# Gathering every expert's query row and value row by transfers of their own

### What is the reference?

```python
def block(xb):
    qh = (xb @ w_q).reshape(PEER_BLOCK, PEER_HEADS, 2, PEER_DK // 2)
    sc = jnp.einsum('thpd,hpnd->thpn', qh, subkeys).astype(jnp.float32)
    s1, i1 = lax.top_k(sc[:, :, 0], PEER_TOPK)
    s2, i2 = lax.top_k(sc[:, :, 1], PEER_TOPK)
    comb = (s1[..., :, None] + s2[..., None, :]).reshape(PEER_BLOCK, PEER_HEADS, PEER_TOPK * PEER_TOPK)
    top, pos = lax.top_k(comb, PEER_TOPK)
    e = (take(i1, pos // PEER_TOPK) * N_KEYS + take(i2, pos % PEER_TOPK))
    gate = jax.nn.softmax(top, axis=-1)
    act = jnp.einsum('thkd,td->thk', u_tab[e], xb).astype(jnp.float32)
    hid = (gate * jax.nn.gelu(act, approximate=False)).astype(xb.dtype)
    return jnp.einsum('thk,thkd->td', hid, v_tab[e])
```

### Which lines change?

Every step issues two indirect transfers of 4 KB rows into the two halves of its buffer, from the same table seen as twice as many rows of half the length. Each half has a ring of semaphores: VectorE waits for u's and TensorE for v's. VectorE writes two lists of indices (2e and 2e+1) in place of one. The last two steps keep the order u, u, v, v, but their u transfers are issued inside the loop.

```diff
@@ GpSimd
+            def half_row(part, j):
+                nc.gpsimd.indirect_dma_start(
+                    row[j % RING][:, part * D:(part + 1) * D], None, ins["uv"].rearrange("e (h d) -> (e h) d", h=2),
+                    bass.IndirectOffsetOnAxis(ap=expert[:, part, j:j + 1], axis=0)).then_inc((s_u, s_v)[part][j % RING], 16)
+
             for j in range(PAIRS):
                 if j == 0:
                     pool.wait_ge(*ps.is_full(("wq", 0, 1)))
                 if j < 3 or j % FOUND == 0:
-                    pool.wait_ge(s_idx, j + 1 if j < 2 else j // FOUND * FOUND + FOUND)
+                    pool.wait_ge(s_idx, 2 * (j + 1 if j < 2 else j // FOUND * FOUND + FOUND))
...
                 elif j >= RING:
                     pool.wait_ge(s_val, j - RING + 1)
+                half_row(0, j)
                 if j < PAIRS - PARTED:
-                    nc.gpsimd.indirect_dma_start(row[j % RING][:], None, ins["uv"], bass.IndirectOffsetOnAxis(
-                        ap=expert[:, j:j + 1], axis=0)).then_inc(s_row[j % RING], 16)
-
-            pool.wait_ge(s_last_idx, 2)
-            for part in range(2):
-                for k in range(PARTED):
-                    j = PAIRS - PARTED + k
-                    nc.gpsimd.indirect_dma_start(
-                        row[j % RING][:, part * D:(part + 1) * D], None, ins["uv"].rearrange("e (h d) -> (e h) d", h=2),
-                        bass.IndirectOffsetOnAxis(ap=last_parts[:, part * PARTED + k:part * PARTED + k + 1], axis=0))\
-                        .then_inc(s_row[j % RING] if part else s_last_u[k], 16)
+                    half_row(1, j)
+
+            for j in range(PAIRS - PARTED, PAIRS):
+                half_row(1, j)
@@ TensorE
-                    pe.wait_ge(s_row[j % RING], 16 * (j // RING + 1))
+                    pe.wait_ge(s_v[j % RING], 16 * (j // RING + 1))
@@ VectorE, found (the index of step 0 likewise)
-                V_.tensor_copy(expert[:, r * TOPK + first:r * TOPK + end], exf[:, mine]).then_inc(s_idx, end - first)
+                for part in range(2):
+                    V_.tensor_scalar(expert[:, part, r * TOPK + first:r * TOPK + end], exf[:, mine], 2.0, float(part), ALU.mult, ALU.add)\
+                        .then_inc(s_idx, end - first)
@@ VectorE, weigh
-                dve.wait_ge(*((s_row[j % RING], 16 * (j // RING + 1)) if j < PAIRS - PARTED
-                              else (s_last_u[j - PAIRS + PARTED], 16)))
+                dve.wait_ge(s_u[j % RING], 16 * (j // RING + 1))
```

More of the change, by code:

```diff
@@ L264, in build @@
     pos, posf, exf = own("pos", [P, TOPK], U32), own("pos_f", [P, TOPK]), own("expert_f", [P, TOPK])
-    expert, last_parts = own("expert", [P, PAIRS], U32), own("last_expert_parts", [P, 2 * PARTED], U32)
+    expert = own("expert", [P, 2, PAIRS], U32)
     gate, gsum, ginv = own("gate", [P, PAIRS]), own("gate_sum", [P, ROUNDS]), own("gate_inv", [P, ROUNDS])
@@ L308, in build @@
         sem("experts_found"), sem("select_steps")
-    s_row = [sem(f"expert_row_in{j}") for j in range(RING)]
-    s_last_u, s_last_idx = [sem(f"last_expert_u_in{k}") for k in range(PARTED)], sem("last_expert_parts_found")
+    s_u, s_v = [[sem(f"expert_{part}_in{k}") for k in range(RING)] for part in ("u", "v")]
     s_dot, s_gelu, s_diag, s_val = sem("acts_made"), sem("gelu_made"), sem("diag_made"), sem("rows_added")
@@ L1318, in best_keys @@
                     ch.wait(ch.n - 1)
-                    V_.tensor_copy(expert[:, 0:1], exf[:, 0:1]).then_inc(s_idx, 1)
+                    for part in range(2):
+                        V_.tensor_scalar(expert[:, part, 0:1], exf[:, 0:1], 2.0, float(part), ALU.mult, ALU.add).then_inc(s_idx, 1)
                 ch.wait()
@@ L1416, in _ @@
                             found(r + 1, FOUND, TOPK)
[L1417 to L1422, removed]
                         elif i == 12:
```

### Where does the old version spend its time?

How to read it: one execution, slowest core, us unless ns; L and a number is a source line. 1 busy time by engine, 2 the same in 40 slices (tenths; PEclk the granted TensorE clock), 3 DMA queues, 4 the chain that set the end, 5 groups by cost and what they waited for, 6 DMA issues and landing times.

```text
span 364.1 us, 4363 instructions; the slowest of 8 cores (359.1 to 364.1 us)
## 1 busy us (share of the span) xinstructions
PE 300.8 (83%) x1472; PEld 205.8 (57%) x1472; DVE 244.1 (67%) x684; ACT 125.2 (34%) x244; POOL 99.7 (27%) x104
## 2 busy tenths in 40 slices
PE   4999999999999999995568994679966776666794
PEld 2788899979899998832123651234722321222284
DVE  0773179899647739566875548884868867887515
ACT  3675078733745434210310000422002113430163
POOL 3420007600000003254334233234332352325004
PEclk9699999999999999999999999989997899999997
DMA  7999567173999997999999999999999999999500
GB/s 172 313 344 325 175 244 237 70 303 117 287 301 338 332 371 252 352 313 329 347 343 332 347 324 346 343 335 332 330 332 347 338 328 347 332 342 328 202 2 29
DMA packets 17397, 104.50 MB, mean 287 GB/s; under 512 B 2400, under 2 KB 3552, under 8 KB 6112
## 3 DMA queue, kind: packets, MB, share of 16 engines
q0 software_dynamic: 9504, 67.11, 54.3%
q1 hardware_dynamic: 7872, 37.12, 30.5%
HBM read 103.96 MB, written 0.26 MB: 286 GB/s over the span
## 4 chain that ended last, share of the span: by engine, by line
PE 40%; DMA 30%; DVE 19%; ACT 6%; issue 4%; DVEq 0%; SPq 0%; POOLq 0%; ACTq 0%
DMA expert_row<-uv,expert 28%; PE bank L536 10%; DVE expert_row L1381 6%; PE bank L765 5%; PE bank L609 3%; PE bank L508 2%; DVE diag L1386 2%; PE bank L509 2%; PE bank L717 2%; PE bank L620 2%; DVE hit L1359 2%; DMA gains_t<-gains_t 2%; PE bank L519 2%; DVE w_low L1054 2%; PE bank L496 1%
## 5 line engine op out<-in xcount | busy, mean ns | idle before, releaser
L765 PE MATMUL bank<-expert_row,diag 128*128 128x512 f32 x256 | 127.4, 632 | 50.2 <-DVE diag L1386 50.0
L765 PEld LDWEIGHTS bank<-expert_row,diag 128*128 128x128 f32 x256 | 46.4, 197 | 122.6 <-issue 121.2
L468 POOL DMA_INDIRECT expert_row<-uv,expert x62 | 67.6, 1091 | 129.7 <-PE bank L765 108.1
L1381 DVE SCALAR_TENSOR_TENSOR expert_row<-expert_row,xf 128x1024 f32<-128x1024 f32 x64 | 78.2, 1221 | 27.8 <-DMA expert_row<-uv,expert 27.5
L1003 ACT ACTIVATE gelu<-acts 128x1 f32<-128x1 f32 x64 | 13.0, 203 | 150.3 <-DVE expert_row L1381 150.1
L1386 DVE TENSOR_SCALAR diag<-dup,gelu,gate 128x128 f32<-128x128 f32 x64 | 26.6, 415 | 27.4 <-ACT gelu L1003 26.4
L1054 DVE TENSOR_TENSOR w_low<-w_raw,w_high 128x2048 fp32r<-128x2048 f32 x13 | 30.1, 2315 | 9.6 <-ACT w_high L825 9.6
L825 ACT ACTIVATE w_high<-w_raw 128x2048 fp32r<-128x2048 f32 x13 | 24.6, 1909 | 7.2 <-DMA w_raw<-weights 5.8
L717 PEld LDWEIGHTS bank<-h_gained_t,w_raw 128*128 128x128 f32 x192 | 22.9, 192 | 3.8 <-issue 3.8
L717 PE MATMUL bank<-h_gained_t,w_raw 128*128 128x64 f32 x192 | 22.6, 272 | 0.0
L508 PE MATMUL bank<-w_high,own_split 128*128 128x256 f32 x88 | 22.1, 287 | 0.3 <-DVE w_low L1054 0.2
(11 more groups left out here) (225 smaller groups left out, 482.9 us busy)
## 6 DMA issues: line engine op xcount, KB each, us to landing
w_raw<-weights SPq DMA_DIRECT2D x25, 1024.0 KB, 13.5
x_t_first_weights<-first SPq DMA_DIRECT2D x8, 640.0 KB, 12.5
x_rows<-x SPq DMA_DIRECT2D x4, 512.0 KB, 18.7
w_ple<-w_ple SPq DMA_DIRECT2D x2, 512.0 KB, 9.4
keys_t<-keys_t SPq DMA_DIRECT2D x1, 1024.0 KB, 6.8
expert_row<-uv,expert POOLq DMA_INDIRECT x62, 13.2
bias<-bias_near SPq DMA_DIRECT2D x1, 384.0 KB, 4.1
valid<-valid SPq DMA_DIRECT2D x1, 256.0 KB, 17.0
```

The source lines that it names most:

```text
L468: nc.gpsimd.indirect_dma_start(row[j % RING][:], None, ins["uv"], bass.IndirectOffsetOnAxis(ap=expert[:, j:j + 1], axis=0)).then_inc(s_row ...
L765: last = mm(acc[half][:], diag[j % DIAGS][:], row[j % RING][:, D + half * SEQ:D + (half + 1) * SEQ], start=False, stop=(j == PAIRS - 1))
L1381: V_.scalar_tensor_tensor(out=u, in0=u, scalar=1.0, in1=XF[:], op0=ALU.mult, op1=ALU.mult, accum_out=acts[:, j:j + 1]).then_inc(s_dot, 1)
```

### What were the times without the change?

| | |
|---|---|
| time, median of 3 | 365.79 us |
| profiled execution | 365.92 us; its slowest core (4) spans 364.1 us |
| spans of the 8 cores | 359.1 to 364.1 us |
| busy, core 4 | PE 83%, DVE 67%, ACT 34%, POOL 27% |
| GpSimd's queue | 9504 packets, 67.11 MB |
| SyncE's queue | 7872 packets, 37.12 MB |
| DMA over the span | 104.50 MB, mean 287 GB/s |
| chain that ended last | PE 40%, DMA 30%, DVE 19%, ACT 6% |
| of it, the wait for expert rows | 28% |
| issue to landing of an expert row | 13.2 us median |

### What did the forecast say?

The prediction took the DMA engines, with a full queue, to bound the kernel. Early u counted nothing; rate +1 us, start +0.6 us and end -0.5 us led to 366.9 us, range 363.8 to 374.0.

### Did it help?

The kernel now needs 3.7% more time.

The changed kernel takes 380.2 us (median of 4 runs, 376.47 to 382.8) against 365.58 us before; the ratio is 1.0369, with a 95% interval of 1.0327 to 1.0411. The profiled execution took 381.33 us; its slowest core, now core 1, spans 379.4 us. In every run of this kernel some cores of one die are longer than those of the other at a lower granted clock, which elsewhere marks a disturbed run and keeps two of these four out of the ratio, but here, as the experiments show, it comes with the change itself.

The account below looks back on a forecast made before the run.

Parts of the forecast that it names:

- The stage is bound by a full DMA queue, and u landing early is worth nothing: From 160 to 340 us DMA is 99% busy; earlier u only frees buffers sooner for a full queue: worth nothing.
- 4 KB rows lose some rate: In the stream of some 190 us, doubled packets cost a quarter of a noisy 2%, 0.5%: +1 us.
- The start: At 140 us, with DMA starved, each gather is completed one issue later, 0.94 us and a 0.30 gap: +0.6 us.
- the end: The first parted gather waited 5.70 us for two buffers at once and now waits for one: -0.5 us.
- GpSimd needs 2.8 us of the 3.1 us of a step: In each step GpSimd's two issues and gaps take 2.8 us against 1 MB in 3.1 us: it just keeps up.
- the upper end: Long side of the range, 374.0 us: if VectorE slows GpSimd's issues, the queue may run thin in places.

Follow-up runs that it names:

- 97 issues: The changed kernel with every odd step but the last gathered whole again by one transfer of 8 KB rows, even steps split: 372.83 us, ratio 1.0143.

### Why the prediction missed

The main cause of the slowdown is that GpSimd now issues twice as many gathers. With 62 tiny transfers of 16 rows of 16 bytes added to the kernel before, and nothing else changed but one wait for them at the end, the time went from 365.51 to 375.43 us; the whole change took 378.02 us on that chip. The cost does not fall on GpSimd but on VectorE. On some cores of one die its operations come up to several microseconds late with no releaser in the trace; TensorE then frees buffers late, GpSimd waits for one (8.53 us in the case looked at), and the DMA queue runs dry (45 GB/s in one stretch of 2 us). This is called a stall here. None of 7 runs of the kernel before on that chip has a core above 364.1 us, and in each of 18 runs with 128 gathers (the tiny ones added, or every row halved) a core of the same die takes 372.3 us or more, so it is no chance of one run. Since the slowest core sets the time, stalls on a few cores cost it all: in the profile of the changed kernel 379.4 us on the worst core against 369.4 us on the longest of the die whose cores do not stall, 10.0 us, and on the other chip 373.7 against 369.0 us.

The second cause, smaller, is the rate of 4 KB rows. From the first gather to the last matmul on value rows, the kernel before takes 206.1 to 208.3 us on its 8 cores, with the tiny transfers added 208.5 to 209.5 us on the die without stalls, and with the change 212.5 to 213.7 us on that die of the same chip. So some 4 us come with the 4 KB rows, and under 2 us, compared across two chips, the added transfers'. It is not a fixed rate for each core: core 2 of the changed kernel, which hardly stalls beside three cores that do, moved 335 GB/s in the middle of the stream, for 337 before.

- *The stage is bound by a full DMA queue, and u landing early is worth nothing.* Right on the cores without stalls. VectorE waited 28.0 us for rows in the middle of the stream, as before (27.5 us). TensorE's weight loads now wait 33.6 us for value rows, but were idle 115.8 us in all against 114.6 us before: nothing was gained and nothing lost by it.
- *4 KB rows lose some rate: 332 against 339 GB/s per full share in one stretch, of which a quarter was taken, +1 us.* This term was mis-sized. On an undisturbed core (one of the die without stalls) the rate fell from 336 at a share of 0.99 to 329 at 1.00, 2%, or 3% per full share, which over the 190 us of the stream is 4 to 6 us; the longest undisturbed core went from 364.1 to 369.4 us, +5.3 us. With as many transfers but 8 KB rows it moved 334 GB/s, against 328 for 4 KB rows on the same chip, about 2%. The stretch that the term was read from came near this by luck: of its 97 packets 69 were whole 8 KB rows, as the parted transfers landed only 8.5 us (median) after their issue; where nothing but their rows flowed, at 338 us, the queue moved 408 GB/s (both below; why so much is open), and the other seven cores gave 286 to 328 per full share in the stretch at 334 us. So it showed little of 4 KB rows. The Trainium skill, "DMA: Bandwidth & Descriptors", section "Why small descriptors are slow (HBM only)", gives some 3 cycles per packet beside 32-byte beats. An estimate from it, 2 times 131 cycles for 259, is 1.2%: the direction agrees, and the measured 2% is larger. Core 4 before the change, its packets from 334 to 336 us, and its stretch at 338 us in the columns of a table of stretches:

```profile
DMA packets 97, 0.64 MB, mean 322 GB/s; under 512 B 9, under 2 KB 9, under 8 KB 28
```

```profile
338.00:340.00 2.00, 1.10 (x3) 0.19 (x1) 1.23 (x2) 0.14 (x1) 0.00 (x0) 1.00 1.00 408
```

- *The start, +0.6 us, and the end, -0.5 us.* The start took half of 1.24 us without a reason. On the undisturbed cores the first dot product came 8.8 to 9.1 us after the first gather, for 8.6 us before, and the second 14.1 us for 14.2 us: the 0.2 to 0.4 us lost were back by then. The end did not gain: from GpSimd's last gather to the last matmul on value rows it takes 14.9 to 15.9 us on cores 4 to 7, for 10.9 to 12.5 us before (a half row lands 12.8 us after its issue, the four parted ones took 8.5 us before).
- *GpSimd needs 2.8 us of the 3.1 us of a step, so it just keeps up, and at worst the queue runs thin.* The first half held: a half row landed 12.8 us after its issue on an undisturbed core, at a DMA share of 1.00. This is nonetheless the step that failed most. It priced the doubled issues by GpSimd's own time alone, and left out that they could make another engine late. So the upper end stood at 374.0 us, and the kernel took 380.2 us.

What stays open is how the transfers make VectorE late. Shown is that GpSimd must issue many: with 66 issues per core there was no stall in the kernel before, and one of 1.5 us with 64 when SyncE loaded the value rows by as many transfers more; with 97 issues, on one chip only, none; with 128 there were stalls in all four profiles taken on the kernels whose other transfers ran at their full rate, and hardly any (3.4 us on one core) where the gathers were split by partitions and moved 223 GB/s. They come on one die of the chip and not on the other, about two thirds of their time in the parts of VectorE's program where experts are picked, a chain of short operations that wait on each other, the rest at the weight matrix and the dot product. Why one die, and which, is open too. That GpSimd has no pause between its issues is not enough: on core 6, which has no stall, it issued from 199.9 to 221.6 us with 0.3 to 0.5 us from one to the next, as on core 1 (0.27 us). And that GpSimd's instruction holds VectorE up while it runs can't be all of it, since on core 1 VectorE still sat idle for 1.53 us when GpSimd had stopped issuing. Whether it is the number of transfers, their descriptors or their completions was not tried.

### What carries over to other kernels?

Splitting a transfer so that half of its data lands earlier pays only where something waits on the data and the DMA engines have time to spare; in a full queue it gained nothing. Price a doubling of GpSimd's gathers not by its busy time but by a cheap trial: add tiny gathers to the old kernel and look at every core, since here the loss showed on VectorE, on one die, and only in the slowest core's span. Keep gathered rows as long as the data allow. And before a rate is read from a short stretch, check which transfers were in flight in it.

### What did the runs show of the hardware?

- Gathers into 64 partitions at a time moved 223 GB/s at a DMA share of 1.02, where gathers into 128 moved 336: the kernel with its steps split by partitions took 465.9 us.
- 62 indirect transfers that carry 256 bytes of data each took the kernel from 365.51 to 375.43 us, by stalls of VectorE on two cores of one die.
- An indirect transfer of rows of 16 bytes made 32 packets with 16 rows and with 128: 11,488 packets in the queue in both runs, for 9504 without them.
- After a stall TensorE's clock is lower. On core 1 of the changed kernel it sat idle for 6.95 us up to 249.5 us, and then worked at a granted clock of 0.50, which is the level of 1.2 GHz (its timeline row, and the stretch behind it):

```profile
249.50 11.36 PE L763 MATMUL bank<-expert_row,diag 128*128 128x512 f32 x20 [6.95 <-DVE diag L1386]
```

```profile
250.00:252.00 2.00, 2.00 (x3) 0.67 (x2) 1.66 (x4) 0.20 (x1) 0.00 (x0) 0.50 0.99 315
```
